# Seven-product second FFN matmul in three of four passes, weight sums taken from small pieces one pass ahead

### What is the reference?

```python
for i in range(DEPTH):
    h = rmsnorm(x, pre_mix_g[i])
    proj = h @ w_in[i] + b_in[i]
    ...
    ya = pool_mixer(z, pool_w[i], pool_scale[i]) @ w_pa[i]
    yb = sgu_mixer(u, v, sgu_ln_g[i], sgu_ln_b[i], sgu_w_s[i], sgu_b_s[i]) @ w_pb[i]
    merged = gates[:, :, 0] * ya + gates[:, :, 1] * yb
    x = x + rmsnorm(merged @ w_o[i], post_mix_g[i])
    h = rmsnorm(x, pre_ffn_g[i])
    f = jnp.square(jax.nn.relu(h @ w_ff1[i])) @ w_ff2[i]
    x = x + rmsnorm(f, post_ffn_g[i])
    gate = jax.nn.sigmoid(x @ w_ple_gate[i])
    e = p[i] @ w_ple_proj[i]
    x = x + rmsnorm(gate * e, post_ple_g[i])
```

### What does the change do?

The order of the seven products becomes M2, M4, M5, M1, M7, M3, M6, and pass 1 uses them as well. The weight sums of layer 1 are formed in pass 0 and those of layer 0 in pass 1. They no longer come from the weight blocks: GpSimd loads pieces (four of 128 x 1024) into free room of tile B's unit 6, and each load waits for the sum before it. Three of the eight sums stand beside the branch products, five in the first FFN matmul, between evictions. Tile B's FFN norm sums stand in A's gate product behind the fifth step in k (counted from 0) instead of the first.

```diff
-M2, M4, M5, M3, M1, M7, M6 = range(7)
+M2, M4, M5, M1, M7, M3, M6 = range(7)
 SLOT0 = NBLK
+SEVEN = 1
+PARTS_AT = {PB1: (0,), O0: (1,), O1: (2,), FF1: (3,), FF1 + 6: (4, 5, 6), FF1 + 7: (7,)}
...
-    if p < L:
+    if p < SEVEN:
         return list(range(NBLK))
-    return [j for j in range(FF2) if j != POOLW] + [SLOT0 + n for n in range(14)] + list(range(GATE0, NBLK))
+    return [j for j in range(FF2) if p < L or j != POOLW] + [SLOT0 + n for n in range(14)] + list(range(GATE0, NBLK))
...
+        PARTS = S[B].U[6][:, 0:4096].rearrange("p (a c) -> p a c", a=4)
...
-                        if k == 1 and f0 == 0 and between is not None:
+                        if k == at and f0 == 0 and between is not None:
...
-                if p < L:
+                if p < SEVEN:
                     for s, j in ((A, 0), (A, 1), (B, 0), (B, 1), (A, 2), (A, 3), (A, 4), (B, 2), (B, 3), (B, 4),
                                  (A, 5), (A, 6), (A, 7), (B, 5)):
                         ff2(s, j)
...
                     ff2(B, 6)
                     ff2(B, 7)
                 else:
-                    for i in (M2, M4, M5, M3, M1, M7):
+                    for i in (M2, M4, M5, M1, M7):
                         seven(p, i)
-                    seven(p, M6, [0])
+                    seven(p, M3, [0])
                     sums(A, p, FFO)
-                    seven(p, M6, [1, 2, 3])
-                ple(A, p, lambda: sums(B, p, FFO))
+                    seven(p, M3, [1, 2, 3])
+                    seven(p, M6)
+                ple(A, p, lambda: sums(B, p, FFO), 1 if p < SEVEN else 5)
...
-                    squares(B, p, FFO, 0, 1, 2, 3)
                     squares(A, p, FFO, 4, 5, 6, 7)
-                    squares(B, p, FFO, 4)
+                    squares(B, p, FFO, 0)
                     rsqrt(A, p, FFO)
-                    squares(B, p, FFO, 5)
-                    x_copy(A, p, 0, 1, 2)
-                    squares(B, p, FFO, 6)
-                    x_copy(A, p, 3, 4, 5)
-                    squares(B, p, FFO, 7)
-                    x_copy(A, p, 6, 7)
+                    squares(B, p, FFO, 1)
+                    x_copy(A, p, 0, 1)
+                    squares(B, p, FFO, 2)
+                    x_copy(A, p, 2, 3)
+                    squares(B, p, FFO, 3)
+                    x_copy(A, p, 4, 5, 6, 7)
+                    squares(B, p, FFO, 4, 5, 6, 7)
                 rsqrt(B, p, FFO)
                 sigmoid_table()
...
             def t6(p, n):
-                q.wait_ge(*mW(p, 4 * M3 + 3))
-                t = hidden(B, 4 * n)
-                e.tensor_tensor(out=t, in0=t, in1=hidden(A, 4 * n), op=ALU.add).then_inc(dT6.hit(p, n), 1)
+                q.wait_ge(*mW(p, 4 * M5 + 3))
+                q.wait_ge(*dT3(p, n))
+                q.wait_ge(*dT1(p, n))
+                e.tensor_tensor(out=hidden(B, 16 + 4 * n), in0=hidden(B, 4 * n), in1=hidden(A, 4 * n), op=ALU.add).then_inc(
+                    dT6.hit(p, n), 1)
...
             def weight_sums(p, *every):
 
                 for n in every:
-                    r, at = n // 2, n % 2 * 1024
                     if n:
-                        q.wait_ge(s_sum[p], 16 * n)
-                    for j in (FF2 + 2 * r, FF2 + 2 * r + 1):
-                        i = BLOCK_AT[p, j]
-                        q.wait_ge(w_in[i % NWBUF].h, 16 * (i // NWBUF + 1))
-                    u, v = (BLOCK_AT[p, FF2 + 2 * r + h] % NWBUF for h in range(2))
-                    a11, a12 = WB[:, u, at:at + 1024], WB[:, u, 2048 + at:3072 + at]
-                    a21, a22 = WB[:, v, at:at + 1024], WB[:, v, 2048 + at:3072 + at]
+                        q.wait_ge(s_sum[1 - p], 16 * n)
+                    q.wait_ge(*s_part(p, n))
+                    a11, a12, a21, a22 = (PARTS[:, i, :] for i in range(4))
                     e.tensor_tensor(out=OB[:, SUMS_OF[M2], :], in0=a21, in1=a22, op=ALU.add)
                     e.tensor_tensor(out=OB[:, SUMS_OF[M5], :], in0=a11, in1=a12, op=ALU.add)
                     e.tensor_tensor(out=OB[:, SUMS_OF[M1], :], in0=a11, in1=a22, op=ALU.add)
...
                 pa(A, p, *range(8))
+                if p < L:
+                    weight_sums(p, 0)
                 pa(B, p, *range(8))
+                if p < L:
+                    weight_sums(p, 1)
                 pb(A, p, 0, 1, 2, 3)
                 pb(B, p, 0, 1, 2, 3)
+                if p < L:
+                    weight_sums(p, 2)
                 pb(A, p, 4, 5, 6, 7)
                 for oc in (0, 2, 4, 6):
...
-                relu_sq(A, p, *range(14, 24))
-                relu_sq(B, p, *range(12, 24))
+                if p < L:
+                    weight_sums(p, 3)
+                    relu_sq(A, p, 14, 15, 16, 17, 18)
+                    weight_sums(p, 4)
+                    relu_sq(A, p, 19, 20, 21, 22, 23)
+                    weight_sums(p, 5)
+                    relu_sq(B, p, 12, 13, 14, 15, 16)
+                    weight_sums(p, 6)
+                    relu_sq(B, p, 17, 18, 19, 20, 21)
+                    weight_sums(p, 7)
+                    relu_sq(B, p, 22, 23)
+                else:
+                    relu_sq(A, p, *range(14, 24))
+                    relu_sq(B, p, *range(12, 24))
                 relu_sq(A, p, *range(24, 32))
                 relu_sq(B, p, *range(24, 32))
-                if p < L:
-                    weight_sums(p, 0)
-                    ahead = {(A, 0): 1, (B, 0): 2, (B, 1): 3, (A, 4): 4, (B, 2): 5, (A, 5): 6, (A, 6): 7}
+                if p < SEVEN:
                     for s, oc in ((A, 0), (A, 1), (B, 0), (B, 1), (A, 2), (A, 3), (A, 4), (B, 2), (B, 3), (B, 4),
                                   (A, 5), (A, 6), (A, 7)):
                         if oc % 2 == 0:
                             o_copy(s, p, FFO, oc)
                         if oc % 4:
                             sq_add(s, p, FFO, oc)
-                        if (s, oc) in ahead:
-                            weight_sums(p, ahead[s, oc])
...
+            def load_parts(p, *every):
+
+                for n in every:
+                    q.wait_ge(*(dSum(p, n - 1) if n else dT[B](p, 7)))
+                    sem, at = s_part.hit(p, n), n % 2 * 1024
+                    for h in range(2):
+                        e.dma_start(out=PARTS[:, 2 * h:2 * h + 2, :],
+                                    in_=wst[1 - p, FF2 + n // 2 * 2 + h].rearrange("p (k c) -> p k c", k=2)[:, :, at:at + 1024]).then_inc(sem, 16)
...
-                    if p0 < L and FF2 <= j0 < GATE0:
-                        q.wait_ge(*dSum(p0, 2 * ((j0 - FF2) // 2) + 1))
...
+                if p < L and j in PARTS_AT:
+                    load_parts(p, *PARTS_AT[j])
...
-                        e.dma_start(out=wsum[p, :, n // 4, :, at:at + 1024].rearrange("s p c -> p s c"), in_=OB).then_inc(s_sum[p], 16)
-                    q.wait_ge(s_sum[p], 16 * 8)
+                        e.dma_start(out=wsum[1 - p, :, n // 4, :, at:at + 1024].rearrange("s p c -> p s c"), in_=OB).then_inc(s_sum[1 - p], 16)
+                    q.wait_ge(s_sum[1 - p], 16 * 8)
```

More of the change, by code:

```diff
@@ L203, in ffo_chunk @@
 def ffo_chunk(s, p, n):
-    return (IN_ORDER if p < L else (ODD_EVEN, EVEN_ODD)[s])[n]
+    return (IN_ORDER if p < SEVEN else (ODD_EVEN, EVEN_ODD)[s])[n]
 def sq_parts(dc):
@@ L287, in build_nc @@
         s_fold = [[sem("fold%d%d" % (l, h)) for h in range(2)] for l in range(L)]
+        s_part = Sig(sem("wpart"), [8, 8, 0, 0], 32)
         s_sum = [sem("sumout%d" % l) for l in range(L)]
@@ L294, in build_nc @@
         mPA, mPB, mO = pair("mPA", 8), pair("mPB", 8), pair("mO", 8)
-        mF1, mF2, mG, mE = pair("mF1", 32), pair("mF2", [8, 8, 0, 0]), pair("mG", 8), pair("mE", 8)
-        mS, mW = pair("mS", 5), sig("mW", [0, 0, 28, 28])
+        mF1, mF2, mG, mE = pair("mF1", 32), pair("mF2", [8, 0, 0, 0]), pair("mG", 8), pair("mE", 8)
+        mS, mW = pair("mS", 5), sig("mW", [0, 28, 28, 28])
         mMask, mFold, mHalo = sig("mMask", 2), sig("mFold", [16, 16, 0, 0]), sig("mHalo", [2, 0, 0, 0])
@@ L300, in build_nc @@
         aGA, aGB, aN = pair("aGA", 8), pair("aGB", 8), pair("aN", 4, [5, 4, 4, 4])
-        aSq, aO, aR = pair("aSq", 40), pair("aO", [8, 8, 4, 4]), pair("aR", 32)
-        aW = sig("aW", [0, 0, 16, 16])
+        aSq, aO, aR = pair("aSq", 40), pair("aO", [8, 4, 4, 4]), pair("aR", 32)
+        aW = sig("aW", [0, 16, 16, 16])
         aH, aX, aG, aRs = pair("aH", 8), pair("aX", 8), pair("aG", 8), pair("aRs", 8)
@@ L308, in build_nc @@
         dPA, dPm, dPB = pair("dPA", 8), pair("dPm", 8), pair("dPB", 8)
[L309 to L312, removed]
+        dO, dSq, dF = pair("dO", [8, 4, 4, 4]), pair("dSq", 16), pair("dF", 32)
+        dSum, dT4, dT3 = sig("dSum", [8, 8, 0, 0]), sig("dT4", [0, 4, 4, 4]), sig("dT3", [0, 4, 4, 4])
+        dT1, dT7, dT6 = (sig(n, [0, 4, 4, 4]) for n in ("dT1", "dT7", "dT6"))
+        dW = sig("dW", [0, 32, 32, 32])
         dM, dR, dE, dEp = pair("dM", 12), pair("dR", 16), pair("dE", 8), pair("dEp", 3)
```

(52 more changed lines are left out.)

### What does the profiler show before the change?

How to read it: one execution, slowest core, us unless ns; L and a number is a source line. 1 busy time by engine, 2 the same in 40 slices (tenths; PEclk the granted TensorE clock), 3 DMA queues, 4 the chain that set the end, 5 groups by cost and what they waited for, 6 DMA issues and landing times.

```text
span 2101.0 us, 30832 instructions; the slowest of 8 cores (2075.3 to 2101.0 us)
## 1 busy us (share of the span) xinstructions
PE 2001.6 (95%) x10616; PEld 1019.6 (49%) x10616; DVE 1250.8 (60%) x1985; ACT 846.5 (40%) x1354; POOL 89.6 (4%) x167
## 2 busy tenths in 40 slices
PE   6999999996999999999699999999989999999986
PEld 4566656664555444444344444444434444444432
DVE  2767584324675858533386584845568576664567
ACT  4452163211756307421175621733156450553225
POOL 0000000000000000000000000000000000000000
PEclk9999999998999999999899999999999999999998
DMA  8446336596544453468688333354553453443542
GB/s 194 73 69 123 61 63 100 105 153 124 102 79 71 94 98 61 79 117 145 141 205 213 74 81 61 66 106 108 153 100 61 71 111 67 75 71 90 153 109 81
DMA packets 50630, 215.65 MB, mean 103 GB/s; under 512 B 3888, under 2 KB 7088, under 8 KB 32176
## 3 DMA queue, kind: packets, MB, share of 16 engines
q0 software_dynamic: 25520, 160.45, 41.4%
q1 hardware_dynamic: 24416, 52.15, 9.5%
q10 hardware_dynamic: 544, 1.08, 0.2%
HBM read 315.38 MB, written 33.55 MB: 166 GB/s over the span
## 4 chain that ended last, share of the span: by engine, by line
PE 77%; DMA 10%; DVE 6%; issue 3%; ACT 3%; DVEq 0%; ACTq 0%; SPq 0%; POOLq 0%
PE PS L394 49%; PE PS L411 10%; PE PS L437 9%; DMA wsum<-SG 8%; PE PS L501 5%; PE PS L454 1%; PE PS L542 1%; ACT U1A L741 1%; ACT U1B L741 1%; DMA WB<-wst 1%; PE PS L460 1%; PE PS L510 1%; PE PS L528 1%; DVE U1B L1335 1%; DVE SG L1449 0%
## 5 line engine op out<-in xcount | busy, mean ns | idle before, releaser
L394 PE MATMUL PS<-U0A,WB 128*128 128x512 bf16 (+2 forms) x2304 | 402.0, 333 | 2.3 <-ACT U56A L822 1.7
L394 PE MATMUL PS<-U0B,WB 128*128 128x512 bf16 x1792 | 395.6, 379 | 0.0
L394 PEld LDWEIGHTS PS<-U0A,WB 128*128 128x128 bf16 x2304 | 223.9, 98 | 166.0 <-issue 3.4
L394 PEld LDWEIGHTS PS<-U0B,WB 128*128 128x128 bf16 x1792 | 174.0, 98 | 203.5
L867 ACT ACTIVATE TMP<-PS 128x512 f32<-128x512 f32 (+1 forms) x256 | 150.7, 598 | 238.5 <-PE PS L394 213.9
L741 ACT ACTIVATE U1A<-PS 128x512 f32<-128x512 f32 (+1 forms) x48 | 27.7, 601 | 303.1 <-PE PS L411 216.8
L1772 POOL DMA_DIRECT2D WB<-wst x121 | 64.0, 530 | 1654.2 <-PE PS L394 1014.2
L1448 DVE TENSOR_TENSOR SG<-WB 128x1024 bf16<-128x1024 bf16 x16 | 11.1, 691 | 140.5 <-DMA wsum<-SG 140.5
L394 PE MATMUL PS<-U3B,WB 128*128 128x512 bf16 x384 | 88.8, 383 | 0.0
L394 PE MATMUL PS<-U3A,WB 128*128 128x264 bf16 (+1 forms) x512 | 88.0, 328 | 0.0
L454 PE MATMUL PS<-U1A,ONEB 128*128 128x264 bf16 (+1 forms) x128 | 29.1, 346 | 47.2 <-DVE U1A L1335 32.5
(11 more groups left out here) (269 smaller groups left out, 3170.5 us busy)
## 6 DMA issues: line engine op xcount, KB each, us to landing
WB<-wst POOLq DMA_DIRECT2D x123, 1024.0 KB, 10.4
wsum<-SG SPq DMA_DIRECT2D x16, 1280.0 KB, 11.4
WB<-wsum POOLq DMA_DIRECT2D x20, 1024.0 KB, 6.2
WB<-wst POOLq DMA_DIRECT2D x8, 512.0 KB, 7.0
wfold<-WB SPq DMA_DIRECT2D x4, 1024.0 KB, 4.6
outT<-XA SPq DMA_DIRECT2D x16, 256.0 KB, 3.7
outT<-XB SPq DMA_DIRECT2D x16, 256.0 KB, 6.2
WB<-wfold POOLq DMA_DIRECT2D x4, 1024.0 KB, 6.1
```

The costliest lines, as they stand in the source:

```text
L394: m = e.matmul(PS[:, bk, 0:w], WB[:, b, k * kstride + fi * 128: k * kstride + (fi + 1) * 128], rhs(k, c0, c0 + w), start=(k == 0), stop=(k ...
```

### How fast was the old version?

| | |
|---|---|
| median of 3 runs | 2101.42 us (2098.83 to 2101.95) |
| the profiled execution, its time | 2102.51 us |
| its span on the slowest core | 2101.0 us |
| the eight cores | 2075.3 to 2101.0 us |
| TensorE busy | 2001.6 us (95%), 10616 products |
| VectorE busy | 1250.8 us (60%) |
| ScalarE busy | 846.5 us (40%) |
| software DMA queue | 160.45 MB, 41.4% of 16 engines |

### What did the forecast say?

The prediction took TensorE, 95% busy, to bound the kernel. From 2101.4 us it took off 50 us of gains and added 44 us of costs, giving about 2095 us, between 2068 and 2122.

### Faster or slower?

New time over old: 1.0404, so slower.

The changed kernel takes 2184.8 and 2185.6 us in its two undisturbed runs, against 2100.4 before (now the median of four runs, 2098.8 to 2102.0): 1.0404 times as long (95% interval 1.0379 to 1.0429). Two further runs had one die at a lower clock (2406.7 and 2521.1 us) and are left out.

What follows compares the result with a forecast made beforehand.

Steps and rivals of the forecast that it cites:

- The gain: Second FFN matmul and gate stage: about 16 us back in pass 0, 25 in pass 1, 9 from later sums B.
- the price of the rounds: Weight-sum rounds: a stall near 19 us in each of two passes, plus about 3 us a pass beside branch products; 44 us.
- the length of a round: Each weight sum: five additions of 0.69 us, then a store of 11.4 us, piece load beside it; about 15.5 us.
- the branch stage: Three weight sums beside the branch products, claimed to cost about 3 us a pass.
- The prediction's own sum for a stall: First FFN matmul: four rounds 62 us, less 48 us until eight banks fill, plus 5 us late start; near 19 us.
- its strongest way to the other side: Piece loads and stores share DMA engines: rounds 18 us, stalls 10 us longer each pass, about 2115 us; slower overall 0.37.
- The way in which the stall comes about: First FFN matmul, rounds 4 to 7: VectorE waits inside the chain, stops evicting; TensorE runs until its eight banks are full.

Runs made afterwards that it cites:

- the kernel with neither transfer: Changed kernel with only the first load of pieces in each pass and all eight stores issued after the last sum: 0.9757 of before, 2049 us.

### Why was the prediction wrong?

The main cause of the measured outcome: each weight sum waits on VectorE, ahead of TensorE's evictions, for the load of its pieces and for the store of the sum before it, and these two and the block loads share the DMA engines. With one load a pass and the stores put behind the last sum, the kernel took 0.9757 of the time before, 2049 us, with every addition still in place; with both in place it took 2185. So the two transfers in the rounds cost 136 us, and they turned a gain of 51 us into a loss of 85.

Point by point:

- The gain was forecast at 50 us: 16 in pass 0, where the norm no longer waits behind the weight sums; 28 in pass 1, 25 of it from the seven products and 3 from the later norm sums of B; 6 from these in passes 2 and 3. Measured by stage it was 56.5: 19.6, 27.7 and 9.2. That part held. In pass 0, 16.8 us were idle time that went and 2.8 the same products at a higher granted clock (1.00, where it had been 0.95).
- The step that failed is the price of the rounds, 44 us: two stalls of 19 us in the first FFN matmuls and 3 us a pass in the branch stage. It has three mis-sized terms, the length of a round, the branch stage and the clock.
- The length of a round. The prediction took 15.5 us: the additions and a store at the 11.4 us of the kernel before, with the load beside it for nothing. The store was sized right, 10.9 us in the median. The load was not free: it took 14.8 us in the median, and 9.3 with the stores put behind the last sum; a store took 8.8 with all but one load left out. Each made the other longer, with the DMA engines at 86 to 96%, and the rounds took 16 to 30 us (the longest waited for a store that took 26.7): 85.9 for the four of pass 0's first FFN matmul and 78.1 in pass 1, where 62 were forecast. The prediction's own sum for a stall (the four rounds, less 48 us of TensorE's work until its banks are full, plus 5 us for the late start) gives 43 and 35 us with these lengths; beyond the kernel with neither transfer TensorE sat idle for 44.5 and 38.3 us there, 83 in all and not 38. The prediction knew the sharing as its strongest way to the other side and gave it 18 us a round and 10 us of stall in each pass, 2115 us in all: the mechanism that came, at far too small a price.
- The branch stage. The three sums there were judged by their additions and a short wait, about 3 us a pass. But VectorE has the branch evictions behind them, and these feed the output product, which waits for the last of them. The rounds were 25.1 and 22.6 us in pass 0, and TensorE sat idle for 23.9 us more in pass 0 and 9.7 in pass 1 than with neither transfer: 34 us in all and not 6.
- The clock was left out. After a stall of 23.7 us in pass 0 the granted clock was 0.65 over the next 4.2 us and 1.00 over the 6 us behind them; the 25 products of the first took 0.166 us each, the 55 of the second 0.109. Over the stretches with the sums it averaged 0.81 to 0.88, a mix of the levels 1.2 and 2.4 GHz, and the same 10552 products were busy 21.8 us longer than in the kernel without the transfers. The Trainium skill (TensorE: Matmul & The Clock Gate, "What's actually happening") describes the slow clock as the default, which activity releases; by that, a stall costs more than its length, and the trace agrees.
- The three together are 82.8 + 33.6 + 21.8, about 138 us, against 136.7 between the two spans.
- With the stores behind the last sum, the four rounds had just the forecast length, 61.8 and 60.3 us, and the stalls were just the forecast ones: 19.1 and 18.6 us of idle time beyond the kernel with neither transfer. That kernel still lost 68 us to it and not 44, for the other two terms remained: 12 us of idle time in the branch stages, and products that were busy 16.9 us longer.
- Taking the stores out of the rounds gained 68 us, leaving out all but one load a pass 68 us as well, and both edits 136.
- The way in which the stall comes about was right: VectorE waits inside its program order, evictions stop, eight banks fill, TensorE stops. With the same transfers placed some 11 chunks apart instead of five, the kernel took 1.0025 of the time before, 79 us less than the change. Even so no gain was left: in the first FFN matmul of pass 0 the rounds then took 21 to 28 us, more than the 19 us between them.

Eleven of the 14 waits ahead of a sum in the changed kernel were named after the load, and still taking the stores away gained as much as taking the loads away. The releaser that a profile names is the transfer that ended last, not the one that made it late.

### What carries over to other kernels?

A transfer's time from the trace holds for the company that it had there. When a change puts a second transfer into the same round, add up what each takes of the DMA engines (share times window, by queue) before calling one of them hidden; here both, together with the weight blocks, filled the engines. And a chain of waits on one buffer in the program order of the engine that evicts must be spaced by more than the longest round, not the mean one, or be fed from two buffers, or stand where no eviction is behind it. None of these three was run here; the widest spacing tried, 19 us, was still under the rounds of 21 to 28.

### What did the runs show of the hardware?

- The same store of 1.31 MB took 5.1 and 7.3 us with an empty software queue and 29.7 us with three block loads (3.15 MB) issued beside it. The Trainium skill (DMA: Bandwidth & Descriptors, "Issuing engines are not separate DMA queues") says that transfers started by different engines run on the same 16 DMA engines and interleave; the trace agrees: the store was issued from SyncE and the loads from GpSimd, and it still took 29.7 us.
- Load and store of a round start at nearly the same moment, and still cost the kernel 68 us each and 136 together. Running side by side hid neither behind the other.
